# Rotary key columns of the second block computed as rows beside the local heads' values, and the input products reordered

### What does this kernel compute?

```python
for l in range(DEPTH_2):
    xn = rms_norm(h, attn_norm[l])
    proj = xn @ w_in[l]
    a_q, a_k, a_v, b_cq, b_ckv, b_kr, c_q, c_k, c_v = jnp.split(proj, IN_OFFSETS, axis=-1)
    o_a = neighbourhood_attention(a_q, a_k, a_v, na_rpb[l])
    o_b = latent_attention(b_cq, b_ckv, b_kr, mla_q_norm[l], mla_w_uq[l],
                           mla_kv_norm[l], mla_w_ukv[l], cos_r, sin_r)
    o_c = window_gqa(c_q, c_k, c_v, swa_sink[l], cos, sin)
...
def latent_attention(c_q, c_kv, k_rope, q_norm, w_uq, kv_norm, w_ukv, cos_r, sin_r):
    q = (rms_norm(c_q, q_norm) @ w_uq).reshape(B, S, MLA_HEADS, MLA_NOPE + MLA_ROPE)
    q_pe = apply_rope(q[..., MLA_NOPE:], cos_r, sin_r)
    kv = (rms_norm(c_kv, kv_norm) @ w_ukv).reshape(B, S, MLA_HEADS, MLA_NOPE + MLA_V)
    k_pe = apply_rope(k_rope[:, :, None, :], cos_r, sin_r)[:, :, 0]
```

### Which lines change?

The 32 rotary key columns are loaded with the value weights (slot 3, 416 columns instead of 384) and come out as rows in the same products; VectorE copies them to `kr_rows`, and four products with the identity turn them to partitions 64 to 95. The values' products move from the end of the list to just behind the latents, the last two neighbourhood chunks move to the end, and VectorE does the rotations of the key and of the latent queries after the keys' products, those of the window heads at the end.

```diff
--- before.py
+++ after.py
@@ -113,9 +113,10 @@
 PROJ1 += [("u", c) for c in range(4)] + [("gate", t) for t in range(T)]
 PROJ1_ACT = ("qk", "u", "gate")
 
-PROJ2 = [("cq", 0), ("cq", 1), ("ckv", 0), ("kr", 0), ("ssq", 0), ("na", 0), ("ssq", 1), ("na", 1)]
-PROJ2 += [("uq", h) for h in range(MLA_H)] + [("na", 2), ("na", 3)] + [("uk", c) for c in range(MLA_H // 2)]
-PROJ2 += [("uv", t) for t in range(T)] + [("swa", c) for c in range(4)] + [("va", t) for t in range(T)]
+PROJ2 = [("cq", 0), ("cq", 1), ("ckv", 0)] + [("va", t) for t in range(T)]
+PROJ2 += [("kr", 0), ("ssq", 0), ("na", 0), ("ssq", 1), ("na", 1)]
+PROJ2 += [("uq", h) for h in range(MLA_H)] + [("uk", c) for c in range(MLA_H // 2)]
+PROJ2 += [("uv", t) for t in range(T)] + [("swa", c) for c in range(4)] + [("na", 2), ("na", 3)]
 PROJ2_ACT = ("cq", "ckv", "kr", "na", "ssq", "uq", "uv", "swa")
 
 
@@ -161,8 +162,8 @@
     return sum((w in takers) == mine for w, _ in plan[:i + 1])
 
 
-IN2 = [(1024, 416), (0, 512), (512, 512), (1440, 384)]
-SLOT_OF2 = {0: ("cq", "ckv", "kr"), 1: ("na",), 2: ("swa",), 3: ("va",)}
+IN2 = [(1024, 384), (0, 512), (512, 512), (1408, 416)]
+SLOT_OF2 = {0: ("cq", "ckv"), 1: ("na",), 2: ("swa",), 3: ("va",)}
 GROUPS2 = ((2, 3, 4), (5, 6, 7), (0, 1))
 
 TWO_PI_PARTS = (6.28125, 0.0019340515136718750, float(2 * np.pi - 6.28125 - 0.0019340515136718750))
@@ -283,7 +284,8 @@
         vm = area(11776, 1536, t=T)
         cq = area(13312, 1536, k=3)
         sq = area(11776, 1536, k=3)
-        rs = area(10240, 1024, k=2)
+        rs = area(7168, 1024, k=2)
+        kr_rows = area(8192, T * MLA_ROPE, t=T)
         wuq = area(2048, 1152, k=2)
         wukv = area(3200, 768)
         kr_raw, kr_new = probs[:, 0:512], probs[:, 512:1024]
@@ -1123,9 +1125,6 @@
                 last_rows(o, t, half, False).then_inc(h2_mm.sem, 1)
 
 
-            def rows(w, i):
-                return slice(HD, MLA_D) if w == "kr" else slice(0, {"uq": MLA_D}.get(w, P))
-
             for l in range(LAYERS):
                 def rows_added(c):
                     if c >= 5:
@@ -1143,21 +1142,25 @@
                         mine = PROJ2[n - 8][0] in PROJ2_ACT
                         took = took2_a if mine else took2_v
                         pe.wait_ge(took.sem, took.at(nth(PROJ2, PROJ2_ACT, n - 8), l))
-                    s = {"cq": 0, "ckv": 0, "kr": 0, "na": 1, "swa": 2, "va": 3}.get(w)
+                    s = {"cq": 0, "ckv": 0, "na": 1, "swa": 2, "va": 3}.get(w)
                     if s is not None:
                         pe.wait_ge(landed2[s], l * (16 * PER_SLOT2) + 16)
-                    if w in ("cq", "ckv", "kr", "na", "swa"):
-                        c0 = {"ckv": 2 * P, "kr": 3 * P}.get(w, i * P)
-                        c1 = c0 + (MLA_ROPE if w == "kr" else P)
-                        pairs = [(slot[s][:, k, c0:c1], xT[:, k, :]) for k in range(K)]
+                    if w in ("cq", "ckv", "na", "swa"):
+                        c0 = 2 * P if w == "ckv" else i * P
+                        pairs = [(slot[s][:, k, c0:c0 + P], xT[:, k, :]) for k in range(K)]
                         if n < 8:
                             took = nrm["v" if n % 2 else "a"]
                             pe.wait_ge(took.sem, took.at(n // 2 + 1, l))
-                        mm = (product(b[rows(w, i), :], pairs) if n else
+                        mm = (product(b[:, :], pairs) if n else
                               first_product(b[:, :], pairs, nrm["a"], nrm["v"], l))
                     elif w == "va":
-                        mm = product(b[:, 0:384], [(xT[:, k, i * P:(i + 1) * P], slot[3][:, k, 0:384])
+                        mm = product(b[:, 0:416], [(xT[:, k, i * P:(i + 1) * P], slot[3][:, k, 0:416])
                                                    for k in range(K)])
+                    elif w == "kr":
+                        pe.wait_ge(took2_v.sem, took2_v.at(nth(PROJ2, PROJ2_ACT, PROJ2.index(("va", T - 1))), l))
+                        for t in range(T):
+                            mm = pe.matmul(b[HD:MLA_D, t * P:(t + 1) * P], kr_rows[:, t, :], ident, start=True,
+                                           stop=True)
                     elif w == "ssq":
                         latent = PROJ2.index(("ckv", 0) if i else ("cq", 1))
                         pe.wait_ge(took2_a.sem, took2_a.at(nth(PROJ2, PROJ2_ACT, latent), l))
@@ -1982,12 +1985,6 @@
                             v.scalar_tensor_tensor(out=cq[:, k, :], in0=cq[:, k, :], scalar=lat_g[:, k:k + 1],
                                                    in1=rs[:, i, :], op0=ALU.mult, op1=ALU.mult)\
                              .then_inc(lat_ready.sem, 1)
-                    if (w, i) == ("uk", 0):
-                        for r in range(1 + MLA_H):
-                            rope(r)
-                    if (w, i) == ("va", 0):
-                        for r in range(1 + MLA_H, len(ROPES2)):
-                            rope(r)
                     if w in PROJ2_ACT:
                         continue
                     v.wait_ge(proj2.sem, proj2.at(n + 1, l))
@@ -1995,8 +1992,14 @@
                     if w == "uk":
                         v.tensor_copy(qk2[0:HD, 14 + 2 * i, :], b[0:HD, :])
                         v.tensor_copy(qk2[0:HD, 15 + 2 * i, :], b[HD:P, :]).then_inc(took2_v.sem, 1)
+                        if i == MLA_H // 2 - 1:
+                            for r in range(1 + MLA_H):
+                                rope(r)
                     else:
-                        v.tensor_copy(va[:, i, :], b[:, 0:384]).then_inc(took2_v.sem, 1)
+                        v.tensor_copy(kr_rows[:, i, :], b[:, 0:MLA_ROPE])
+                        v.tensor_copy(va[:, i, :], b[:, MLA_ROPE:416]).then_inc(took2_v.sem, 1)
+                for r in range(1 + MLA_H, len(ROPES2)):
+                    rope(r)
                 attention(PAIRS2, att2, table2, place2, c, l)
 
                 for n in range(6 * T):
```

### What did one profiled run look like?

One profiled execution on the slowest core, in us unless ns is written; L12 is line 12 of the kernel. 1 busy time (PEld: TensorE's weight loads), 2 busy tenths in 40 slices (PEclk: granted clock), 3 DMA queues, 4 the chain that ended last, 5 costly groups with the idle time before them and its releaser, 6 DMA issues.

```text
span 2186.0 us, 23068 instructions
## 1 busy us (share of the span) xinstructions
PE 2022.1 (93%) x8800; PEld 933.9 (43%) x8800; DVE 626.4 (29%) x1244; ACT 419.0 (19%) x865; POOL 234.8 (11%) x294
## 2 busy tenths in 40 slices
PE   8998878788799999699999999999998799999997
PEld 3444343333344554344444443445553344444442
DVE  3125421110542663401111111244654211111113
ACT  1033011111311650111110111213532011111112
POOL 5004111110021150000000000020330000000000
PEclk9999979999899999799999999999999899999999
DMA  9032369997813020399999999612202499999996
GB/s 350 25 120 76 131 260 426 429 425 325 311 51 100 31 35 2 122 431 430 431 431 431 431 432 428 261 55 87 35 2 87 186 431 431 432 431 431 431 431 290
DMA packets 73381, 583.97 MB, mean 267 GB/s; under 512 B 10285, under 2 KB 14445, under 8 KB 40288
## 3 DMA queue, kind: packets, MB, share of 16 engines
q1 hardware_dynamic: 59760, 551.83, 60.5%
q0 software_dynamic: 13552, 31.21, 4.6%
HBM read 571.32 MB, written 16.25 MB: 269 GB/s over the span
## 4 chain that ended last, share of the span: by engine, by line
PE 77%; DMA 13%; DVE 5%; issue 2%; POOL 1%; ACT 1%; SPq 0%; DVEq 0%; POOLq 0%; ACTq 0%
PE bank L824 29%; PE bank L915 27%; DMA ring<-in_w_gate_up 7%; PE bank L949 4%; PE bank L858 3%; PE bank L908 3%; DMA ring<-in_w_up 2%; PE bank L890 2%; PE bank L869 2%; DMA ring<-in_w_down 2%; PE bank L845 2%; PE bank L967 1%; DMA arena<-rows_x,arena 1%; DMA arena<-in_rpb 1%; PE bank L932 1%
## 5 line engine op out<-in xcount | busy, mean ns | idle before, releaser
L915 PE MATMUL bank<-ring,arena 128*64 128x512 f32 x3072 | 668.3, 593 | 7.2 <-DVE arena L1626 2.8
L915 PEld LDWEIGHTS bank<-ring,arena 128*64 128x64 f32 x3072 | 216.7, 137 | 442.4 <-issue 423.0
L908 PE MATMUL bank<-ring,arena 128*64 128x512 f32 x768 | 182.4, 628 | 39.7 <-DMA ring<-in_w_gate_up 28.2
L824 PE MATMUL bank<-xT_or_o,ring 128*128 128x512 f32 (+1 forms) x480 | 208.2, 592 | 0.0
L824 PE MATMUL bank<-ring,xT_or_o 128*128 128x512 f32 (+1 forms) x512 | 207.7, 566 | 0.0
L1653 DVE TENSOR_TENSOR arena<-arena,bank 128x512 f32<-128x512 f32 x32 | 22.0, 687 | 608.6 <-PE bank L915 608.6
L824 PE MATMUL bank<-arena 128*128 128x128 f32 (+4 forms) x1228 | 174.6, 298 | 5.5 <-DVE arena L1620 4.8
L824 PEld LDWEIGHTS bank<-arena 128*128 128x128 f32 (+1 forms) x1228 | 150.5, 196 | 46.7 <-issue 42.6
L824 PEld LDWEIGHTS bank<-ring,xT_or_o 128*128 128x128 f32 x512 | 97.0, 190 | 107.3 <-issue 89.9
L824 PEld LDWEIGHTS bank<-xT_or_o,ring 128*128 128x128 f32 (+1 forms) x480 | 88.5, 185 | 117.2 <-issue 116.7
L908 PEld LDWEIGHTS bank<-ring,arena 128*64 128x64 f32 x768 | 62.5, 144 | 148.0 <-issue 147.0
(11 more groups left out here) (281 smaller groups left out, 1647.7 us busy)
## 6 DMA issues: line engine op xcount, KB each, us to landing
ring<-in_w_down SPq DMA_DIRECT2D x80, 2048.0 KB, 17.2
ring<-in_w_gate SPq DMA_DIRECT2D x64, 2048.0 KB, 18.8
ring<-in_w_up SPq DMA_DIRECT2D x64, 2048.0 KB, 21.8
ring<-in_w_gate_up SPq DMA_DIRECT2D x32, 2048.0 KB, 21.3
ring<-in_w_in SPq DMA_DIRECT2D x8, 2048.0 KB, 19.9
ring<-in_w_out SPq DMA_DIRECT2D x6, 2048.0 KB, 21.5
rows_y<-arena POOLq DMA_DIRECT2D x8, 512.0 KB, 16.6
ring<-rows_y SPq DMA_DIRECT2D x8, 512.0 KB, 7.2
```

The source lines that it names most:

```text
L824: mm = pe.matmul(o, lhs, rhs, start=(i == 0), stop=(i == len(pairs) - 1))
L908: mm = pe.matmul(o[C * n:C * n + C, :], lhs, rhs, start=(i == 0), stop=(i == len(pairs) - 1))
L915: mm = pe.matmul(o[C * half:C * half + C, :], lhs[k], krows[s0 + part][:, k - 4 * part, half * 512:(half + 1) * 512], start=(k == 0), stop ...
```

### What were the times without the change?

| | |
|---|---|
| median of 3 runs | 2189.49 us (2188.89 to 2190.54) |
| profiled execution | 2188.02 us, span 2186.0 us |
| granted TensorE clock, mean | 0.97 |
| TensorE busy | 2022.1 us (93%) |
| VectorE / ScalarE / GpSimd busy | 626.4 / 419.0 / 234.8 us |
| DMA | 583.97 MB, mean 267 GB/s |

### Faster or slower?

Change in run time: -0.29%.

| | before | after |
|---|---|---|
| median | 2188.89 us (7 runs, 2186.48 to 2190.54) | 2181.91 us (7 runs, 2180.50 to 2183.01) |
| profiled span | 2186.0 us | 2178.5 us |
| TensorE busy | 2022.1 us | 2012.3 us |
| VectorE busy | 626.4 us | 627.3 us |
| mean granted clock | 0.97 | 0.97 |

The ratio is 0.9971, 95% interval 0.9962 to 0.998: the change made the kernel 7.0 us faster by these medians (6.3 us by the ratio). A later set of 17 runs of the kernel before has a median of 2187.98 us; against it the changed kernel is 6.1 us faster. So the times put the gain at 6 to 7 us.

The account below looks back on a forecast made before the run. TensorE was taken to set the pace of the second block's input products, so time saved there moves everything behind it. 6.9 - 1.7 - 0.95 - 0.9 = 3.4 us per layer, 6.7 us for two, gives 2182.8 us, range 2179.5 to 2187.0 us.

Parts of the forecast that it names:

- The removed product: Input products, second block: dropping the rotary key product, 16 records with a 512-wide stream, saves 6.9 us per layer.
- The widened product: Values' product: 32 more columns, 416 for 384, make 64 records cost 1.7 us more per layer.
- The turn: Four small turning products, 8 records of 128 columns, add about 0.9 to 1.0 us per layer by the transposes' pace.
- The new wait: Ahead of the turn, TensorE waits about 0.9 us per layer for VectorE's two copies of the last values' product.
- The rotations: Window heads' last rotation, with 13.9 us of products behind its columns instead of 20.8 us, should end earlier and stay covered.
- The rival of a slower kernel: Later rotations queue GpSimd's key copies and window moves; attention waits about 5 us per layer, 2193 us; chance of slower 0.04.

### Why was the prediction right?

The main cause: TensorE's stream of input products is 3.5 us shorter in each of the second block's two layers, and in this stretch TensorE sets the time. Measured from the first input product to the first scores of attention, the stretch went from 122.30 and 122.32 us to 118.76 and 118.84 us. That is 7.02 us for both layers; the medians differ by 6.98 us (2188.89 to 2181.91 us), and by 6.1 us against the later 17 runs of the kernel before. The forecast was 6.7 us less than 2189.49 us, 2182.8 us.

The terms, each as forecast per layer and as measured:

| term, us per layer | forecast | measured |
|---|---|---|
| key product of 32 stationary columns gone | -6.9 | -6.99 |
| values' product 416 columns wide for 384 | +1.7 | +1.62 |
| four turning products | +0.95 | +1.10 |
| TensorE waits for VectorE's two copies | +0.9 | +0.82 |
| sum | -3.35 | -3.45 |

Each term was off by 0.08 to 0.15 us, and the misses partly cancel, so the sum fits better than its terms do.

- **The removed product.** The forecast priced a product with 32 stationary columns by the pace of those with 128. The records bear it out: 594 ns for one with 32 stationary columns, 592 ns for one with 128; the product held TensorE for 6.99 us in the kernel with only the new order, the key still a product of columns (from its start at 1425.52 us to the next piece at 1432.51 us). The Trainium skill, "TensorE: Matmul & The Clock Gate", section "Part 3: Packing small matmuls — row/col tiling", says that with fewer than 128 rows or columns most of the array sits idle. This trace fits that: the narrow product took as long as the full one, 594 against 592 ns. The piece behind the narrow product is slower too: the sum of squares took 1.82 us from start to start behind it, and 1.72 us behind a product of 128 columns in the kernel with the key rows in the old order. That is part of why the same work, put back into the changed kernel, cost 7.2 us per layer and not 7.0 us.
- **The widened product.** Where the key's columns are the streaming side, they cost by their count. The stream of values took 1425.52 - 1404.79 = 20.73 us at 384 columns and 1421.37 - 1399.02 = 22.35 us at 416, in the kernels with the new order alone and with the turn one entry later, where nothing waits behind it. That is 1.62 us for the 32 columns. So moving them from the stationary to the streaming side brought 5.4 us per layer before the turn.
- **The turn.** Its 8 records take 0.99 us from start to start, and the product behind them begins 0.11 us slower (6.97 us to the next piece where it is 6.86 us elsewhere). The forecast, made from the pace of the transposes in attention, priced the first part and missed the second. These figures are from the kernel with the turn one entry later. In the changed kernel the piece behind the turn takes the same 1.82 us as it did behind the old product, so the split between turn and wait is known only to 0.1 us; their sum, 1.9 us, comes out the same either way.
- **The new wait.** With the turn one entry later, behind the sum of squares, the second layer's stretch was 118.02 us where it is 118.84 us: the wait cost 0.82 us per layer, on the path. The forecast of 0.9 us counted the second copy in addition to the first; they start 0.11 us apart and overlap, so the idle time was 0.75 us, next to the 0.70 us that attention waited for a single copy before.
- **The rotations.** The claim was that they stay covered with only 13.9 us of products behind the last window chunk. The last rotation ended 7.8 us ahead of attention. One part of the argument held only as a fact of the trace and not as a gain: the last rotation's transfer no longer runs beside weight loads (VectorE waited 4.15 us for it and not 10.37 us), but it was covered before as well, so this brought nothing. The reserve ahead of attention even shrank, from 9.2 to 7.8 us.
- **The rival of a slower kernel**, that the later rotations make GpSimd's key copies and the window heads' moves queue and attention wait about 5 us in each layer, did not come about. Its first half did: twelve of GpSimd's move issues came in one piece behind the key copies. The slack took it up.

The order is not a cause of the gain. With the new order alone, the key still a product of columns, the kernel took 2187.39 us, ratio 1.000 (0.999 to 1.001), and the stretch 122.31 us. But it is a condition: with the key rows in the old order, the values last, attention waited 12.4 us in each layer for the key's move, rotation and copies, and the kernel took 2211.80 us (two runs).

That TensorE's time counts in full here was tested the other way too: with eight products of 32 stationary columns put back into the changed kernel the stretch grew by 7.2 us in each layer and the time by 13.1 us, to 2195.05 us.

### What carries over to other kernels?

A narrow block of weight columns is dear as the stationary side (its time is that of the tokens that stream past it, 7.0 us here for 32 columns) and cheap as a widening of a product whose weights stream (1.6 us here). When results then lie the wrong way round, price the turn (1.1 us) and the wait for the copy that feeds it (0.8 us), and put another product between the last producer and the turn. Whatever hangs on the moved result has to come early enough in the order that its chain ends under other products; check this first, as here it decides between 7 us gained and 23 us lost.

### What did the runs show of the hardware beside this?

- An idle time of 12.4 us on TensorE, in the kernel with the key rows in the old order, cost more than itself. The granted clock fell to 0.50 (1.2 GHz) in it, and the eight score records behind it took 6.01 and 6.75 us where they take 3.70 us at 1.00. What was expected of that kernel, 2206 us, lacked this term; it took 2211.80 us. The Trainium skill, "TensorE: Matmul & The Clock Gate", section "Part 1: The HAM clock gate (the "warmup" mystery)", says that the throttled clock is the default state and that activity lifts it. By that, the first scores after a long idle time run slow and later ones do not; the trace agrees, with 0.50 for the first 2.5 us (from 1528.5 us) and 1.00 from 1534 us on. The short waits left the clock alone: from 1380 to 1498 us in the changed kernel, with its wait of 0.75 us, it is 1.00.
- GpSimd's key copies took 608 ns each (3.39 us for six) in the kernel with the key rows in the old order, where VectorE did nothing beside them, and a median of 1064 ns in the changed kernel, where VectorE rotated at the same time; some of VectorE's operations beside them took 1.09 us where they take 0.68 us alone. The kernel before shows the same (a median of 1065 ns), so this is no effect of the change. The Trainium skill, "SBUF — State Buffer", section "SBUF: two separate sides", says that a GpSimd operation that reads SBUF and a VectorE operation with two inputs in SBUF lock each other out of a shared pair of ports. These durations fit that; no run here took the pair apart from other causes.

```profile
1469.11 5.72 POOL L760 COPY arena<-probs 32x512 f32<-32x512 f32 x6
1471.70 1.09 DVE L1975 TENSOR_TENSOR arena<-arena,tables 32x512 f32<-32x512 f32 x1
```
